# A fetch per token for the v rows with sums on four column tiles, and projection outputs evicted by ScalarE alone

**Profile.** How to read it: one execution, slowest core, us unless ns; L and a number is a source line. 1 busy time by engine, 2 the same in 40 slices (tenths; PEclk the granted TensorE clock), 3 DMA queues, 4 the chain that set the end, 5 groups by cost and what they waited for, 6 DMA issues and landing times.

```text
span 4383.9 us, 53928 instructions
## 1 busy us (share of the span) xinstructions
PE 3300.6 (75%) x21455; PEld 2052.8 (47%) x21455; DVE 2124.1 (48%) x5284; ACT 789.9 (18%) x1990; POOL 1746.3 (40%) x1738
## 2 busy tenths in 40 slices
PE   5878589659998638776888775986699972776776
PEld 2767466327675324333555444653477740222222
DVE  3352754555403486645643246445552158755441
ACT  0231121222211101122121110212211110111111
POOL 1000334423210146665566332344231115777773
PEclk8989799979999769997999987998799996999998
DMA  8506667736454679997789865685454537999996
GB/s 308 195 14 226 180 225 251 256 129 202 152 189 138 235 250 345 344 340 255 262 315 392 296 189 177 225 299 209 142 196 146 191 120 259 380 394 380 402 408 215
DMA packets 346473, 1077.48 MB, mean 246 GB/s; under 512 B 30466, under 2 KB 34696, under 8 KB 346096
## 3 DMA queue, kind: packets, MB, share of 16 engines
q0 software_dynamic: 231168, 829.37, 53.8%
q1 hardware_dynamic: 115056, 244.66, 15.5%
HBM read 1070.24 MB, written 3.67 MB: 245 GB/s over the span
## 4 chain that ended last, share of the span: by engine, by line
PE 45%; DMA 18%; DVE 16%; POOL 12%; issue 6%; ACT 3%; SPq 0%; DVEq 0%; ACTq 0%
PE ps L2072 15%; DMA arena<-in_peer_v,arena 13%; POOL arena L1952 11%; PE ps L569 6%; PE ps L1552 5%; DVE arena L2017 3%; PE ps L1565 2%; DMA ring<-in_w_mod 2%; PE ps L1661 2%; DMA arena<-in_peer_u,arena 2%; PE ps L1280 2%; PE ps L1578 1%; PE ps L1288 1%; PE ps L1242 1%; PE ps L406 1%
## 5 line engine op out<-in xcount | busy, mean ns | idle before, releaser
L2072 PE MATMUL ps<-arena 128*128 128x512 f32 x3072 | 1559.7, 641 | 602.9 <-DMA arena<-in_peer_v,arena 492.2
L1952 POOL DMA_INDIRECT arena<-in_peer_u,arena x768 | 842.7, 1097 | 1223.7 <-DVE arena L2017 939.0
L2072 PEld LDWEIGHTS ps<-arena 128*128 128x128 f32 x3072 | 568.5, 200 | 1421.4 <-issue 977.5
L2017 DVE CUSTOM_DVE_ANT_1 arena<-arena,hT 128x1024 f32<-128x1024 f32 x768 | 929.5, 1222 | 606.4 <-DMA arena<-in_peer_u,arena 594.5
L1952 POOL DMA_INDIRECT arena<-in_peer_v,arena x768 | 784.8, 1022 | 721.0 <-PE ps L2072 544.2
L569 PE MATMUL ps<-hT,ring 128*128 128x256 f32 (+1 forms) x2496 | 464.3, 346 | 120.9 <-DVE arena L593 111.7
L569 PEld LDWEIGHTS ps<-hT,ring 128*128 128x128 f32 x2496 | 410.4, 205 | 203.0 <-DVE arena L593 115.9
L2054 ACT ACTIVATE arena<-const,arena 128x128 f32<-128x128 f32 x768 | 285.1, 396 | 894.5 <-PE ps L2072 880.8
L1552 PE MATMUL ps<-hT,ring 128*128 128x128 f32 (+1 forms) x1536 | 263.7, 329 | 1.9 <-DMA ring<-in_w_in 1.3
L1552 PEld LDWEIGHTS ps<-hT,ring 128*128 128x128 f32 x1536 | 237.6, 193 | 48.7 <-issue 28.6
L1599 DVE TENSOR_TENSOR arena<-ps,arena 128x128 f32<-128x128 f32 (+1 forms) x32 | 11.5, 358 | 300.5 <-PE ps L1565 300.5
(11 more groups left out here) (332 smaller groups left out, 3545.4 us busy)
## 6 DMA issues: line engine op xcount, KB each, us to landing
ring<-in_w_in SPq DMA_DIRECT2D x60, 2048.0 KB, 10.2
ring<-in_w_mod SPq DMA_DIRECT2D x24, 2048.0 KB, 9.1
ring<-in_w_br SPq DMA_DIRECT2D x12, 2048.0 KB, 8.9
ring<-in_w_out SPq DMA_DIRECT2D x8, 2048.0 KB, 9.1
ring<-in_peer_wq SPq DMA_DIRECT2D x8, 2048.0 KB, 7.9
arena<-in_peer_u,arena POOLq DMA_INDIRECT x768, 6.5
arena<-in_peer_v,arena POOLq DMA_INDIRECT x768, 6.3
ring<-in_w_in SPq DMA_DIRECT2D x4, 1536.0 KB, 8.9
```

The source lines that it names most:

```text
L1952: pool.indirect_dma_start(buf[n % NB], None, table, bass.IndirectOffsetOnAxis(ap=row_no[t][:, k:k + 1], axis=0))\
L2017: nc.vector.tensor_tensor_reduce(row, row, hT[:, :, P * (t0 + t):P * (t0 + t + 1)], 1.0, 0.0, ALU.mult, ALU.add, row_dot[t][:, k:k + 1]).t ...
L2072: ins = nc.tensor.matmul(row_acc[c][:, :], diag[n % 4], vrow[n % NB][:, 512 * c:512 * (c + 1)], start=(k == 0), stop=(k == P - 1))
```

**Old kernel.**

| | before |
|---|---|
| median of 3 runs (lowest to highest) | 4403.35 us (4385.29 to 4405.1) |
| the profiled execution's own time | 4385.74 us |
| its span | 4383.9 us |
| PE, PEld busy | 3300.6 us (75%), 2052.8 us (47%) |
| DVE, POOL, ACT busy | 2124.1 us (48%), 1746.3 us (40%), 789.9 us (18%) |
| mean granted TensorE clock | 0.898 |
| HBM read | 1070 MB, 245 GB/s over the span |

**Task.**

```python
h = layer_norm(x) * (1.0 + sc_a) + sh_a
t, new_ctx = token_mix(h, p, ctx)                 # attention | retention | RWKV-7, gated and merged
x = layer_norm(DEEPNORM_ALPHA * x + gt_a * t, p['ln_a_g'], p['ln_a_b'])
h = layer_norm(x) * (1.0 + sc_f) + sh_f
f = peer(h, p['peer_wq'], p['peer_keys'], p['peer_u'], p['peer_v'])
x = layer_norm(DEEPNORM_ALPHA * x + gt_f * f, p['ln_f_g'], p['ln_f_b'])
...
# peer, for one block of 128 tokens; eidx: 8 heads x 16 experts for each token
act = jax.nn.gelu(jnp.einsum('nkd,nd->nk', u[eidx], xb)) * g
return jnp.einsum('nk,nkd->nd', act, v[eidx])
```

**Modification.** u rows are fetched as before. The v rows are fetched for each token: token m's 128 rows, slot k's on partition k. So the row numbers (kept also as floats in `row_f`) and the weights are turned by PE once a tile (`turn_at`), after all 128 dots of the tile, and v fetches of a tile can begin only then. The sum over a token's 128 slots is a matmul with one used column of 32: the column of weights stands in a strip of zeros that is read at an offset, so that the sum lands on the token's PSUM partition. Four tokens (a quad) use the four column tiles (`tile_position`); a tile has 32 quads of 8 matmuls. The diagonals go; ACT copies 4 columns a quad (`strip`). u and v rows share one ring of buffers, 6 for p and 8 for s, in one order of fetches (`FETCH`). END goes from 162 to 270 steps for p's experts and from 298 to 410 for s's, and `RIDE` spreads them anew. All 39 projection outputs are evicted by ACT. The last norm's scale and shift go to hT and gate.

```diff
-ROWBUF = {"p": 3, "s": 4}
+ROWBUF = {"p": 6, "s": 8}
...
-RIDE = {"s": {"proj": (0, 62, 39), "ret": (62, 82, 2), "prep": (82, 94, 3), "scan": (94, 130, 24), "merge": (130, 170, 60)},
-        "p": {"proj": (0, 112, 39), "ret": (112, 134, 2), "prep": (134, 150, 3), "scan": (150, 190, 12),
-              "merge": (190, 304, 60)}}
+RIDE = {"s": {"proj": (0, 110, 39), "ret": (110, 130, 2), "prep": (130, 142, 3), "scan": (142, 192, 24), "merge": (192, 280, 60)},
+        "p": {"proj": (0, 150, 39), "ret": (150, 180, 2), "prep": (180, 200, 3), "scan": (200, 260, 12),
+              "merge": (260, 420, 60)}}
...
             def act_proj(act):
                 for z in range(NZ):
                     pump("act", "proj", z)
-                    if z % 2 == 0:
-                        act.wait_ge(sem("proj"), at("proj", z + 1))
-                        nc.scalar.activation(ZT[:, z, :], z_bank(z), ACT.Copy).then_inc(sem("z_act"), 1)
+                    act.wait_ge(sem("proj"), at("proj", z + 1))
+                    nc.scalar.activation(ZT[:, z, :], z_bank(z), ACT.Copy).then_inc(sem("z_act"), 1)
...
             def dve_proj(dve, link):
...
-                    if z % 2:
-                        dve.wait_ge(sem("proj"), at("proj", z + 1))
-                        nc.vector.tensor_copy(ZT[:, z, :], z_bank(z)).then_inc(sem("z_dve"), 1)
...
+            strip = [area(STRIP + 256 * b, 256, r="p (g x) -> p g x", g=4) for b in range(2)]
...
-            def meet(m):
...
-                return m + LAG + GAP * (m // P)
+            def turn_at(t):
+
+                return 134 + 140 * t
+
+            def quad_at(t, j):
+
+                return turn_at(t) + 6 + 4 * j + 3
+
+            def token(m):
+
+                return 32 * (m % 4) + m // 4
+
+            END = quad_at(nt - 1, 31) + 3
+            FETCH = sorted([(P * t + k, 0, t, k) for t in range(nt) for k in range(P)] +
+                           [(quad_at(t, m // 4), 1, t, m) for t in range(nt) for m in range(P)])
...
             def pool_rows(pool):
...
+                i = 0
                 for v in range(END):
...
+                    while i < len(FETCH) and (i < NB or FETCH[i - NB][0] <= v):
+                        _, which, t, k = FETCH[i]
+                        if which and v < turn_at(t) + 3:
+                            break
...
+                        if i >= NB:
+                            row_used(pool, i - NB)
...
             def act_rows(act):
...
-                        nc.scalar.activation(diag[made % 4], ident, ACT.Copy, scale=row_w[t][:, k:k + 1])\
-                            .then_inc(sem("diag"), 1)
...
+                        for j in range(32):
+                            if v == quad_at(t, j) - 2:
+                                if 32 * t + j >= 2:
+                                    act.wait_ge(sem("v_used"), at("v_used", 32 * t + j - 1))
+                                columns = row_wT[t].rearrange("p (g i) -> p g i", g=4)[:, :, j:j + 1]
+                                nc.scalar.activation(strip[j % 2][:, :, 31:32], columns, ACT.Copy).then_inc(sem("strip"), 1)
...
             def pe_rows(pe):
...
+                        if v == turn_at(t):
+                            pe.wait_ge(sem("row_w"), at("row_w", P // GROUP * (t + 1)))
                             pe.wait_ge(sem("peer_res"), at("peer_res", 2 * t))
...
+                            nc.tensor.transpose(row_acc[0][:, 0:P], row_f[t], ident)
+                            nc.tensor.transpose(row_acc[1][:, 0:P], row_dot[t], ident).then_inc(sem("rows_T"), 1)
...
+                                for c in range(2):
+                                    for g in range(4):
+                                        if c == 0:
+                                            rows.append(row_here(pe, 1, t, 4 * j + g))
+                                        ins = nc.tensor.matmul(row_acc[c][32 * g:32 * g + 32, :],
+                                                               strip[j % 2][:, g, 31 - j:63 - j],
+                                                               rows[g][:, 512 * c:512 * (c + 1)],
+                                                               start=(j == 0), stop=(j == 31), tile_position=(0, 32 * g))
+                                ins.then_inc(sem("v_used"), 1)
```

More of the change, by code:

```diff
@@ L1935, in dve_softmax @@
                                              fsum.rearrange("p (h o) -> p h o", o=1).to_broadcast([P, nh, TOPK]), ALU.mult))
-            def meet(m):
-                return m + LAG + GAP * (m // P)
[L1943 to L1947, removed]
-            def pool_rows(pool):
[L1950 to L1955, removed]
-                for v in range(END):
[L1957 to L1968, removed]
-                    if v == NROW + 1:
@@ new lines, in turn_at @@
+            def turn_at(t):
[7 more added lines that the diff above has]
+                           [(quad_at(t, m // 4), 1, t, m) for t in range(nt) for m in range(P)])
+            FETCH_NO = {f[1:]: i for i, f in enumerate(FETCH)}
@@ new lines, in row_here, with row_used @@
+            def row_here(eng, which, t, k):
+                i = FETCH_NO[which, t, k]
+                per = [len(range(b, 2 * NROW, NB)) for b in range(NB)]
+                eng.wait_ge(sem(f"row_in_{tag}{i % NB}"), 16 * (per[i % NB] * l + i // NB + 1))
+                return rowbuf[i % NB]
+            def row_used(eng, i):
+                _, which, t, k = FETCH[i]
+                if which:
+                    eng.wait_ge(sem("v_used"), at("v_used", 32 * t + k // 4 + 1))
+                else:
+                    eng.wait_ge(sem("u_used"), at("u_used", P * t + k + 1))
@@ L2062, in pe_rows @@
             def pe_rows(pe):
-                n = 0
                 for v in range(END):
-                    while n < NROW and meet(n) <= v:
-                        t, k = divmod(n, P)
-                        if k == 0 and t:
+                    for t in range(nt):
+                        if v == turn_at(t):
+                            pe.wait_ge(sem("row_w"), at("row_w", P // GROUP * (t + 1)))
                             pe.wait_ge(sem("peer_res"), at("peer_res", 2 * t))
-                        pe.wait_ge(sem("diag"), at("diag", n + 1))
-                        row_here(pe, "v", n)
-                        for c in range(2):
-                            ins = nc.tensor.matmul(row_acc[c][:, :], diag[n % 4], vrow[n % NB][:, 512 * c:512 * (c + 1)],
-                                                   start=(k == 0), stop=(k == P - 1))
-                        ins.then_inc(sem("v_used"), 1)
-                        n += 1
+                            nc.tensor.transpose(row_acc[0][:, 0:P], row_f[t], ident)
+                            nc.tensor.transpose(row_acc[1][:, 0:P], row_dot[t], ident).then_inc(sem("rows_T"), 1)
+                        for j in range(32):
+                            if v == quad_at(t, j):
+                                if j == 0:
+                                    pe.wait_ge(sem("no_T"), at("no_T", t + 1))
+                                    pe.wait_ge(sem("w_T"), at("w_T", t + 1))
+                                pe.wait_ge(sem("strip"), at("strip", 32 * t + j + 1))
+                                rows = []
+                                for c in range(2):
[7 more added lines that the diff above has]
+                                ins.then_inc(sem("v_used"), 1)
```

107 lines of the change are left out of this document (67 added, 40 removed).

**Predicted.** TensorE was 45% of the chain of waits and the expert stream more than a third; DMA and POOL filled the tail. 4386 - 240 (s0, s1) - 55 (p1) + 85 (tail) = 4176 us, range 3980 to 4370.

**Effect.** Run time went down by 4.1%.

The changed kernel takes 4218.1 us (median of 4 runs, 4212.06 to 4226.37) where the kernel before took 4404.23 on the same chip: ratio 0.9586, 95% interval 0.9552 to 0.9619. The forecast was 4176 us, the range 3980 to 4370. The profiled execution took 4226.37 us, its span is 4224.6. It was the slowest of its four, the profiled one of before the fastest of its own, so the two profiles differ by 159 us where the medians differ by 186.

What follows compares the result with a forecast made beforehand.

Steps and rivals of the forecast that it cites:

- the tail: s1's experts at the end: u alone 280 us, 28 quads at 12, 35 at 6.0; 865 against 780, +85 us.
- p1: Stretch with s0's experts, 256 rows: projection -60, ret and prep +20, scan +46, merge and what follows -61; together -55 us.
- A quad's price: 16 records on four column tiles: 1.9 us where the host keeps TensorE busy, 3.6 us in the tail at low clock.
- rival 4: Column tiles don't overlap: a quad takes 6.9 us, nothing is relieved, the loop is 16 us; above 4524 us; chance 0.03.
- The scan of s: Scans of s0 and s1: 57 us goes, 12.5 quads of 1.9 us (24 us) come; 33 us gained each.
- Ret and prep of s, and its projection: s0 and s1, each: projection gains 20 us as v rows go and u dots come; ret and prep gain 60.
- Rival 2: VectorE bounds the projections, added dots add in full: s0 and s1 +14, p1 0; 4304 us; chance 0.18.
- The merge of s: Merges of s0 and s1: 49 us goes, 20 quads (38 us) and 4 of lateness come; 7 us gained each.
- rival 3: Ring of buffers in the tail and p1 makes it slower: loop 16 us instead of 12, 4524 us; chance 0.12.
- Rival 1: More gain, hosts lose all expert waits: s hosts -170 us each, p1 -110, tail +10; 3956 us; chance 0.13.
- rival 5: A pause at each change of tile shape, 0.2 us x 2 x 128 quads in the hosts, 51 us: 4227; chance 0.04.
- Evictions at nothing: Projection evictions moved to ScalarE: nothing counted beyond 8 us off VectorE's busy time; in p0, too, nothing.

Runs made afterwards that it cites:

- e6: e3 without column tiles, one token at a time over the whole array, for the experts of p and s; 4588.83 us, ratio 1.0441.
- e9: e3 plus s's selection units 3 and 4 at steps 118 and 180, with p's experts advanced in s0's and s1's prep and scan; 4072.56 us, ratio 0.9238.
- e3: Changed kernel, but for the experts of s quads go row by row and each row's buffer is released by itself; 4086.15 us, ratio 0.9294.
- e2: The kernel before, with only the projection evictions moved to ScalarE; 4373.4 us, ratio 0.9941.
- e1: Changed kernel with projection outputs evicted as before, even z by ScalarE and odd z by VectorE; 4235.69 us, ratio 0.9638.
- e11: e3 plus s's selection units 3 and 4 at steps 118 and 180, with odd projection outputs evicted by VectorE again; 4066.91 us, ratio 0.9245.

**Why the prediction was right, and where it was off.**

The direction was right, and so was the mechanism: the four tiles overlap, s0 and s1 gain, the tail pays for the loop of buffers. The size is closer than its parts, and that is luck: by the profiles s0 and s1 gave 273 us (240 forecast), p1 gave 5 (55 forecast), the tail took 116 (85 forecast). Point by point:

- **A quad's price.** 1.9 us on a busy TensorE is what the scan and the merge show (1.93 above). The four tiles overlap with 32 columns as with 2; rival 4 is out, and e6 gives the difference. Its 3.6 us for a quad in the tail did not show as such: a quad there stands half done between landings.
- **The scan of s.** Forecast 33 us each, measured 36 and 35. The step of 41 us came out as 38.9.
- **Ret and prep of s, and its projection.** Forecast 80 a host, measured 111 and 118. The projection alone gave 34 of it (319 to 285 us, 20 forecast) and ret with prep 77 (194 to 117, 60 forecast). VectorE still had 57 us without work in the projection (50 allowed), but only 228 us of work, not 240. s0's scan starts 109 us earlier, 80 forecast. Rival 2, that the added dots lengthen these projections, is out.
- **The merge of s** is the first step that failed: -7 forecast, +9 and +19 measured. I counted TensorE's time for 20 quads and 4 us of lateness, but not the transfers: 70 v fetches instead of 28 are issued in it and share the DMA with the weights, and the DMA's busy share rose from 0.49 to 0.67 (the windows 1183:1450 before, 1040:1310 after). The chain of the changed kernel in 1038:1330 shows both waits:

```profile
by line: PE ps L1546 26.5%; PE ps L1559 14.5%; PE ps L2118 12.3%; PE ps L1572 8.1%; PE ps L1655 7.5%; DMA arena<-in_peer_v,arena 6.2%; DMA ring<-in_w_out 4.3%; DMA ring<-in_w_mod 3.8%; ACT hT L532 1.9%; DVE stat L248 1.8%; POOL arena L342 1
```

  6.2% + 4.3% of 292 us are 31 us of landings, of v rows and of the output weights. In e9, with 42 v fetches in the merge instead of 70, the chain of the merge (1085:1400) names neither:

```profile
by line: PE ps L1546 26.8%; PE ps L1559 13.3%; DMA ring<-in_w_mod 12.3%; PE ps L1655 9.8%; PE ps L2119 6.5%; PE ps L405 6.3%; PE ps L1572 4.5%; ACT hT L532 1.8%; DVE stat L248 1.6%; POOL arena L342 1.6%; PE ps L1669 1.4%; POOL arena L346 1.
```

  The merge is 34 to 44 us shorter there, of which some 13 are TensorE's time of the 7 quads that left (1.92 each), with the price paid elsewhere.
- **p1** was the largest miss: -55 forecast, -5 measured. The projection took 343 us (-43, -60 forecast), because VectorE had 305 us of work, as reckoned (310), and 38 of waits, not 20. Here VectorE does set the pace, as rival 2 had it, but the added dots did not eat the whole gain. Ret and prep came to 201 us (+37, +20 forecast), the scan to 205.6 (+57, +46 forecast): its quads took 99 / 7.5 = 13.2 us, not 12. The merge was 330.4 against 321 (-56, -61 forecast). In the scan and the merge the loop of the ring is a good part of it: e3 takes 14 and 22 us off.
- **The tail** was +116, +85 forecast. Its parts: 284 us for u alone (280), 352 for 28 quads, 12.6 each with the tail's first (336), 236 for v alone and the turn (221), 24 to the end (28). The period in the middle, 12.6 us on average, is near the forecast of 12 because errors cancel in part, which is luck too. I took the low clock for the matmuls after the last landing, 2.7 us; they took 2.05 on average over the 28 quads. I took 5.4 us for a landing; it was 6.3. The four fetches took 4.1 from the first to the last, not 3.75, and POOL went on 0.3 us after the quad, not 0.1. The price of 2.7 rested on the 0.54 of the earlier trace rows, but that row shows the clock of a TensorE that works 1.84 of 81 us, not of quads that come in a row. The windows show those, at the start of one quad and then behind its last row (the clock is the third value from the end):

```profile
3714.00:3716.00 2.00, 2.00 (x4) 0.18 (x2) 0.00 (x0) 0.00 (x0) 1.55 (x2) 0.50 0.95 307
3718.00:3719.00 1.00, 1.00 (x10) 0.22 (x2) 0.00 (x0) 0.00 (x0) 0.00 (x0) 1.00 1.02 401
```

  TensorE has done nothing for 4.7 to 6.3 us when a quad's first row lands, and in 26 of the 28 quads the clock is 0.50, the 1.2 GHz level, in the first microsecond. Behind the last landing it was 1.0, the 2.4 GHz level, in 21 of the 28. So what the Trainium skill says ("TensorE: Matmul & The Clock Gate", section "HAM oscillation"), that each burst behind a DMA wait starts cold, agrees with the trace for a quad's first records, but the quad as a whole is not cold.
- **The ring as the wait** (rival 3's mechanism) is shown by e3: 132 us of the median hang on it. The price that rival 3 put on it, a loop of 16 us, did not occur.
- **Rival 1** (more gain, 0.13) did not come for p1 and the tail; its sum in the prediction is off by 10, since its terms give 3946 us, not 3956.
- **The drain** (rival 5). The Trainium skill ("TensorEngine Tiling (Array Packing)", Key Properties) says that changing the mode drains the engine. No trace row shows it as time:

```profile
875.03 0.68 PE L1285 MATMUL ps<-arena 64*64 64x64 f32 x16
875.64 1.92 PE L2118 MATMUL ps<-arena 128*32 128x512 f32 x16
877.49 1.15 PE L1274 MATMUL ps<-arena 64*64 64x64 f32 x32
```

  From tiles of 64 x 64 to 128 x 32 and back, each group starts 0.07 us before the modelled end of the one ahead.
- **Evictions at nothing** was wrong for the kernel before (26 to 31 us by e2) and can't be told from right in the new one (e1, e11). Why e2 gains was not traced beyond the 30 us that TensorE waits less.

**What to carry to other kernels.**

When buffers come free in groups, price the loop: issue of the group, the last landing, the work that can't start before it. Here it was 12.6 us against an issue pace of 10.2, and releasing each buffer by itself, with the work ordered so that its owner ends early, brought it to 10.5. A relief of one engine is worth what the stretch's bound allows: where GpSimd, the DMA or VectorE sets the pace, moving work between stages only moves the wait, and work that used to be hidden beside it (here the selections) appears.

**What was unexpected of the hardware.**

The order of matmuls over column tiles did not matter: four records in a row on one tile, then on the next, took 1.94 us for 16, as the interleaved order did (1.93), so a busy tile did not block the issue to the others. And changing the shape of tiles left no gap that the trace shows: from 64 x 64 to 128 x 32 and back, and from the whole array to 128 x 32 and back in s0's merge, each group starts 0.07 to 0.08 us before the modelled end of the one ahead.
